# Expert stage of a two-block model: float32 matmuls become three split products of 512 columns, 63 blocks instead of 64, and gathers skip padding

## The edit

Each float32 operand of the expert stage is split into a high part (ScalarE's copy to fp32r) and a low part (VectorE's difference), and each product is the sum of three fp32r products: high with high, high with low, low with high. Gate and up lie side by side, so that one product covers 512 columns. Weights are loaded into two raw buffers, freed by the split, and two pairs of split buffers feed TensorE. The stage runs 63 blocks. The route stage marks padding rows with token 2048 and unused blocks with expert 32; both are out of bounds, and the gathers move nothing for them. The whole row buffer is set to zero once.

```diff
-NBLK = 2 * S // P + NE
+NBLK = 2 * S // P + NE - 1
...
-                nc.vector.memset(zero[:], 0)
+                nc.vector.memset(absent[:], S)
...
-                chain.link(nc.vector.tensor_scalar(be[:], be[:], float(NE - 1), float(P), ALU.min, ALU.mult))
+                chain.link(nc.vector.tensor_scalar(be[:], be[:], float(P), None, ALU.mult))
...
-        wg = st.sb("wg", [P, NB, KD * DE])
-        wu = st.sb("wu", [P, NB, KD * DE])
-        wd = st.sb("wd", [P, NB, KE * D])
-        xT = st.sb("xT", [P, 2, KD, P])
+        wr = st.sb("wr", [P, 2, 2, GU])
+        wh = st.sb("wh", [P, 2, 2, GU], F32R)
+        wl = st.sb("wl", [P, 2, 2, GU], F32R)
+        wd = st.sb("wd", [P, 2, KE * D])
+        wdh = st.sb("wdh", [P, 2, KE * D], F32R)
+        wdl = st.sb("wdl", [P, 2, KE * D], F32R)
+        xh = st.sb("xh", [P, 2, KD, P], F32R)
+        xl = st.sb("xl", [P, 2, KD, P], F32R)
...
+                def down(n, k, free):
+                    freed, loaded, at = ahead(pool, n - 1, n + 1, n)
+                    if free or k >= 2:
+                        pool.wait_ge(dlo_ready, freed)
+                        nc.gpsimd.tensor_tensor(none[:, 1:2], none[:, 0:1], none[:, 0:1], ALU.add)
+                    nc.gpsimd.tensor_tensor(dx[:, k:k + 1], wi[:, bass.ds(at, 1)], none[:, 0:1], ALU.add).then_inc(dx_ready, 1)
+                    pool.wait_ge(dx_ready, loaded)
+                    nc.gpsimd.tensor_tensor(none[:, 2:3], none[:, 0:1], none[:, 0:1], ALU.add)
+                    weights = bass.IndirectOffsetOnAxis(dx[:, k:k + 1], 0)
+                    pool.indirect_dma_start(wd[:, k % 2], None, views["wd"], weights, bounds_check=NE * P - 1,
+                                            oob_is_err=False).then_inc(wd_loaded[k % 2], 16)
 
                 def load(n, k, free):
-
+                    freed, split, loaded, at = ahead(pool, n - (NB - 1), PARTS * n - PARTS, n + 1, n)
                     if free:
-                        pool.wait_ge(y_done, n - (NB - 1))
-                    nc.gpsimd.tensor_tensor(ix[:, k, 0:1], rt[:, bass.ds(n, 1)], none[:, 0:1], ALU.add)
-                    nc.gpsimd.tensor_tensor(ix[:, k, 1:2], wi[:, bass.ds(n, 1)], none[:, 0:1], ALU.add).then_inc(ix_ready, 1)
-                    pool.wait_ge(ix_ready, n + 1)
-                    nc.gpsimd.tensor_tensor(none[:, 1:2], none[:, 0:1], none[:, 0:1], ALU.add)
+                        pool.wait_ge(t_done, freed)
+                        nc.gpsimd.tensor_tensor(none[:, 3:4], none[:, 0:1], none[:, 0:1], ALU.add)
+                    nc.gpsimd.tensor_tensor(ix[:, k, 0:1], rt[:, bass.ds(at, 1)], none[:, 0:1], ALU.add)
+                    nc.gpsimd.tensor_tensor(ix[:, k, 1:2], wi[:, bass.ds(at, 1)], none[:, 0:1], ALU.add).then_inc(ix_ready, 1)
+                    pool.wait_ge(ix_ready, loaded)
+                    nc.gpsimd.tensor_tensor(none[:, 4:5], none[:, 0:1], none[:, 0:1], ALU.add)
                     rows = bass.IndirectOffsetOnAxis(ix[:, k, 0:1], 0)
                     weights = bass.IndirectOffsetOnAxis(ix[:, k, 1:2], 0)
-                    pool.indirect_dma_start(x[:, k], None, d["hf"], rows).then_inc(x_loaded[k], 16)
-                    pool.indirect_dma_start(wg[:, k], None, views["wg"], weights).then_inc(gu_loaded[k], 16)
-                    pool.indirect_dma_start(wu[:, k], None, views["wu"], weights).then_inc(gu_loaded[k], 16)
-                    pool.indirect_dma_start(wd[:, k], None, views["wd"], weights).then_inc(wd_loaded[k], 16)
+                    pool.indirect_dma_start(x[:, k], None, d["hf"], rows, bounds_check=S - 1,
+                                            oob_is_err=False).then_inc(x_loaded[k], 16)
+                    if free or k >= 2:
+                        pool.wait_ge(lo_ready, split)
+                        nc.gpsimd.tensor_tensor(none[:, 5:6], none[:, 0:1], none[:, 0:1], ALU.add)
+                    for q, name in enumerate(("wg", "wu")):
+                        pool.indirect_dma_start(wr[:, k % 2, q], None, views[name], weights, bounds_check=NE * P - 1,
+                                                oob_is_err=False).then_inc(gu_loaded[k % 2], 16)
 
                 for k in range(NB):
                     load(k, k, False)
-                with pool.Fori(1, NBLK // NB) as i:
+                    if k:
+                        down(k - 1, k - 1, False)
+                down(NB - 1, NB - 1, False)
...
-                def gate_up(n, b, m):
+                def gate_up(n, b):
                     k = b % 2
-                    pe.wait_ge(gu_loaded[b], 32 * m)
-                    pe.wait_ge(xT_a, n + 1)
-                    pe.wait_ge(xT_v, n + 1)
-
-                    for q, w in enumerate((wg, wu)):
-                        for kd in range(KD):
-                            mm = nc.tensor.matmul(psG[k][:, q], xT[:, k, kd], w[:, b, kd * DE:(kd + 1) * DE],
-                                                  start=(kd == 0), stop=(kd == KD - 1))
+                    pe.wait_ge(hi_ready, PARTS * n + PARTS)
+                    pe.wait_ge(lo_ready, PARTS * n + PARTS)
+                    pe.wait_ge(xh_ready, n + 1)
+                    pe.wait_ge(xl_ready, n + 1)
+                    for kd in range(KD):
+                        high = wh[:, k, :, kd * DE:(kd + 1) * DE]
+                        low = wl[:, k, :, kd * DE:(kd + 1) * DE]
+                        nc.tensor.matmul(psG[k][:], xh[:, k, kd], high, start=(kd == 0), stop=False)
+                        nc.tensor.matmul(psG[k][:], xh[:, k, kd], low, start=False, stop=False)
+                        mm = nc.tensor.matmul(psG[k][:], xl[:, k, kd], high, start=False, stop=(kd == KD - 1))
                     mm.then_inc(g_done, 1)
...
                     for half in range(2):
+                        out = psY[:, half * 512:(half + 1) * 512]
                         for j in range(KE):
-                            mm = nc.tensor.matmul(psY[:, half * 512:(half + 1) * 512], aT[:, j],
-                                                  wd[:, b, j * D + half * 512:j * D + (half + 1) * 512],
-                                                  start=(j == 0), stop=(j == KE - 1))
+                            cols = slice(j * D + half * 512, j * D + (half + 1) * 512)
+                            nc.tensor.matmul(out, ah[:, j], wdh[:, b % 2, cols], start=(j == 0), stop=False)
+                            nc.tensor.matmul(out, ah[:, j], wdl[:, b % 2, cols], start=False, stop=False)
+                            mm = nc.tensor.matmul(out, al[:, j], wdh[:, b % 2, cols], start=False, stop=(j == KE - 1))
                     mm.then_inc(y_done, 1)
...
+                def highs(n, b, m):
+                    act.wait_ge(gu_loaded[b % 2], 32 * m)
+                    for q in range(2):
+                        nc.scalar.copy(wh[:, b % 2, q], wr[:, b % 2, q]).then_inc(hi_ready, 1)
+
+                def high_down(n, b, m):
+                    act.wait_ge(wd_loaded[b % 2], 16 * m)
+                    nc.scalar.copy(wdh[:, b % 2], wd[:, b % 2]).then_inc(dhi_ready, 1)
+
+                def a_turned(n):
+                    act.wait_ge(at_done, n + 1)
+                    nc.scalar.copy(ah[:], psA[:]).then_inc(ah_ready, 1)
+
                 def turned(n, k):
                     act.wait_ge(t_done, n + 1)
-                    nc.scalar.copy(xT[:, k, KD // 2:KD], psT[:, KD // 2:KD]).then_inc(xT_a, 1)
+                    nc.scalar.copy(xh[:, k], psT[:]).then_inc(xh_ready, 1)
...
+                def step(n, b, i):
+                    left = NBLK - n if isinstance(n, int) else NB
+                    a_turned(n)
+                    if left > 1:
+                        high_down(n + 1, b + 1, 2 * i + 1 + (b + 1) // 2)
+                    if left > 2:
+                        highs(n + 2, b, 2 * i + 2 + b // 2)
+                    if left > 1:
+                        exps(n + 1, (b + 1) % 2)
+                    if left > 2:
+                        turned(n + 2, b % 2)
+                    back(n, b % 2, 2 * i + b // 2 + 1)
...
+                nc.vector.memset(x[:], 0.0).then_inc(x_set, 1)
...
+                def lows(n, b):
+                    for q in range(2):
+                        dve.wait_ge(hi_ready, PARTS * n + q + 1)
+                        nc.vector.tensor_tensor(wl[:, b % 2, q], wr[:, b % 2, q], wh[:, b % 2, q],
+                                                ALU.subtract).then_inc(lo_ready, 1)
+
                 def turned(n, k):
-                    dve.wait_ge(t_done, n + 1)
-                    nc.vector.tensor_copy(xT[:, k, 0:KD // 2], psT[:, 0:KD // 2]).then_inc(xT_v, 1)
+                    dve.wait_ge(xh_ready, n + 1)
+                    nc.vector.tensor_tensor(xl[:, k], psT[:], xh[:, k], ALU.subtract).then_inc(xl_ready, 1)
...
+                def low_down(n, b):
+                    dve.wait_ge(dhi_ready, n + 1)
```

(150 more changed lines are left out.)

## What the kernel has to compute

```python
nb = P // MOE_BLK                       # 64 blocks of 128 rows
row_tok = jnp.full((P,), T, jnp.int32).at[dest].set(flat_tok[order])
block_e = jnp.minimum(jnp.searchsorted(pad_ends, jnp.arange(nb) * MOE_BLK, side='right'), N_EXPERTS - 1)
x_rows = x_pad[row_tok].reshape(nb, MOE_BLK, D)

def expert(args):
    xb, e = args                        # 128x1024, w_g and w_u 1024x256, w_d 256x1024
    return (jax.nn.silu(xb @ w_g[e]) * (xb @ w_u[e])) @ w_d[e]

y = lax.map(expert, (x_rows, block_e)).reshape(P, D)
out = jnp.zeros((T + 1, D)).at[row_tok].add(y * row_w[:, None])[:T]
```

## Baseline

| what | value |
|---|---|
| time, median of 3 | 5796.84 us (5794.6 to 5806.87) |
| span of the profiled execution | 5793.5 us |
| TensorE matmul busy over the span | 4702.5 us (81%) |
| VectorE, ScalarE busy | 2544.3 us (44%), 1792.3 us (31%) |
| GpSimd busy | 885.5 us (15%) |
| DMA traffic over the span | 585.82 MB, mean 101 GB/s |
| DMA traffic, 4700 to 5450 us | 268.00 MB, mean 357 GB/s |
| expert stage | about 4696 to 5446 us of the span |

### Profiler output for the unedited kernel

One profiled execution on the slowest core, in us unless ns is written; L12 is line 12 of the kernel. 1 busy time (PEld: TensorE's weight loads), 2 busy tenths in 40 slices (PEclk: granted clock), 3 DMA queues, 4 the chain that ended last, 5 costly groups with the idle time before them and its releaser, 6 DMA issues. The chain is left out here.

```text
span 5793.5 us, 60370 instructions
## 1 busy us (share of the span) xinstructions
PE 4702.5 (81%) x19045; PEld 3173.1 (55%) x19045; DVE 2544.3 (44%) x4044; ACT 1792.3 (31%) x3683; POOL 885.5 (15%) x933
## 2 busy tenths in 40 slices
PE   7999778789999795996555999934459749999688
PEld 4554432256666585884102666634448637777466
DVE  4444139955555432103595455435543412222255
ACT  1111010067777522223211445412222111221255
POOL 0000100000000010000001222116620043333110
PEclk9999775589999897998655777767779579999899
DMA  3111211010000152113412110022234259999632
GB/s 115 50 51 44 100 49 29 8 20 11 9 11 9 70 174 101 61 51 103 103 33 46 36 36 21 7 55 76 76 104 167 75 211 364 369 363 366 252 120 96
DMA packets 243255, 585.82 MB, mean 101 GB/s; under 512 B 64635, under 2 KB 121099, under 8 KB 214353
## 3 DMA queue, kind: packets, MB, share of 16 engines
q1 hardware_dynamic: 193341, 311.84, 17.2%
q0 software_dynamic: 49824, 272.92, 12.8%
HBM read 452.48 MB, written 132.19 MB: 101 GB/s over the span
## 5 line engine op out<-in xcount | busy, mean ns | idle before, releaser
L700 PE MATMUL M_ps<-M_kb,M_qb 64*128 64x512 bf16 (+3 forms) x1088 | 412.4, 503 | 228.3 <-DVE M_mx L728 91.2
L859 DVE TENSOR_TENSOR C_el<-C_e,C_eh 128x512 fp32r<-128x512 f32 (+1 forms) x544 | 374.4, 690 | 364.6 <-ACT C_eh L891 364.6
L332 PE MATMUL A_psG<-A_w,A_uT 128*128 128x512 f32 (+1 forms) x1312 | 516.0, 553 | 14.4 <-DVE A_w L372 6.3
L728 DVE TENSOR_REDUCE M_mx<-M_ps 128x1032 f32 (+1 forms) x320 | 381.9, 1227 | 44.7 <-PE M_ps L700 29.0
L890 ACT ACTIVATE C_e<-C_psS 128x512 f32<-128x512 f32 (+1 forms) x544 | 325.8, 599 | 240.6 <-PE C_psS L911 240.5
L700 PEld LDWEIGHTS M_ps<-M_kb,M_qb 64*128 64x128 bf16 (+1 forms) x1088 | 94.3, 118 | 545.6 <-DVE M_mx L728 264.0
L332 PEld LDWEIGHTS A_psG<-A_w,A_uT 128*128 128x128 f32 x1312 | 249.0, 192 | 260.0 <-issue 252.4
L891 ACT ACTIVATE C_eh<-C_psS 128x512 fp32r<-128x512 f32 (+1 forms) x544 | 321.8, 592 | 0.0
L2826 DVE COPY X_xT<-X_psT 128x512 f32<-128x512 f32 x64 | 44.2, 691 | 488.0 <-PE X_psT L2724 488.0
L909 PE MATMUL C_psS<-C_qh,C_kh 65*128 65x512 f32 (+1 forms) x544 | 221.2, 407 | 37.4 <-DVE C_ql L838 30.6
L2735 PE MATMUL X_psG<-X_wg,X_xT 128*128 128x256 f32 x1024 | 233.7, 382 | 5.0 <-DMA X_wu<-in_w_up_e,X_ix 4.8
(11 more groups left out here) (491 smaller groups left out, 9694.5 us busy)
## 6 DMA issues: line engine op xcount, KB each, us to landing
y<-X_y SPq DMA_DIRECT2D x64, 512.0 KB, 4.6
L_xs<-xm SPq DMA_DIRECT2D x64, 256.0 KB, 3.6
A_x<-in_x SPq DMA_DIRECT2D x16, 512.0 KB, 4.6
A_w<-in_w_in SPq DMA_DIRECT2D x4, 2048.0 KB, 18.1
gates<-A_gs SPq DMA_DIRECT2D x16, 512.0 KB, 2.7
O_mixed<-attn SPq DMA_DIRECT2D x32, 256.0 KB, 3.8
O_gt<-gates SPq DMA_DIRECT2D x16, 512.0 KB, 4.6
O_rs<-in_x SPq DMA_DIRECT2D x16, 512.0 KB, 3.3
```

Source lines behind the costliest of these rows:

```text
L332: m = nc.tensor.matmul(psG[g][:, 0:width], uT[:, k, kd], w[:, kd, c0:c0 + width], start=(kd == 0), stop=(kd == KD - 1))
L700: mm = nc.tensor.matmul(ps[slot][:, c:c + w], qb[:, k, t * P:(t + 1) * P], kb[:, k, k0 + c:k0 + c + w], start=True, stop=True)
L728: nc.vector.reduce_max(mx[:, at, piece], ps[slot][:, 0:kw], AX_X).then_inc(m_done, 1)
L859: nc.vector.tensor_tensor(el[0:rows, slot], e[0:rows, slot], eh[0:rows, slot], ALU.subtract).then_inc(el_done, 1)
```

## A guess before measuring

Transfers were to bound used blocks, VectorE's chain unused ones: 47 x 11.4 + 16 x 10.8 = 709 us against 730; first block 3 us more, last steps 6 less. So 24 us off 5796.8: 5773 us, range 5730 to 5818.

## Measured

Change in run time: +0.67%.

The changed kernel takes 5838.17 us (5836.7 to 5839.09) against 5796.84 us before. The ratio is 1.0067, with an interval of 1.0049 to 1.0085: slower by some 40 us. The span of the profiled execution is 5835.2 us. From the first load of the expert stage to the first load of the stage behind it pass 804.7 us (4689.54 to 5494.27), before 757.2 us (4696.20 to 5453.44); the stage also began 6.7 us earlier, and the stages around it differ by no more than that.

The account below looks back on a forecast made before the run.

Parts of the forecast that it names:

- TensorE leaves the path: Expert stage: 12 triples of split products at 0.70 us cost 8.4 us, with transposes about 9.8 us a block, no longer bounding.
- VectorE's chain of 10.8 us: Dependent chain of an expert-stage step: transposes and high copy 1 us, down copy 2, three differences 6.9, gating 0.9.
- A difference of 2048 columns: VectorE's 128x2048 subtraction in the expert stage: some 2.3 us each, three a block.
- A used block takes 11.4 us: Expert-stage block with an expert: 4.0 MB moved in 10.9 us, taken as 11.4 us for down weights just in time or late.
- An unused block takes 10.8 us: The 16 expert-stage blocks without an expert go at the length of the dependent chain, 10.8 us each.
- The strongest way to the slow side: Expert stage: load, high copy and differences run in sequence, used blocks 12.3 us, ending about 5815 us; chance of slower overall 0.24.
- 47 used blocks, and the skipping saves little where it matters: Expert stage: about 47 of 63 blocks have an expert, and each still moves 4.0 MB instead of 4.2 MB.
- The first block costs 3 us more: Start of the expert stage: the first block's splits add some 3 us.
- full clock: TensorE in the expert stage: three split products of 512 columns were put at 0.70 us.

## Looking back

### Why the prediction was wrong

The prediction was 5773 us, 24 us faster; the kernel took 5838.17 us, 41 us slower.

The main cause: VectorE's differences of 128x2048, raw weights minus high part, read two inputs from SBUF, and while one runs, GpSimd's next instruction stands still until it ends. GpSimd has four gathers and eight tiny index operations to do for each block, among 6.9 us of such differences, so the gather of the down weights goes out late and the whole step waits for it. With the high part in these differences replaced by a constant in PSUM (which leaves its subtraction out) and all else kept, at the same 2.28 us each, the kernel took 5786.2 us instead of 5838.2; with the index operations taken out instead it took 5786.2 us as well. These 52 us are more than the whole loss of 41 us. Once the index operations are out, the order of the gathers costs as much again: the down weights stand behind the 2 MB of the next block and behind its wait for free buffers. With both the index operations out and the down gather first, the kernel took 5730.7 us (ratio 0.9895 to the kernel before); with the down gather first alone 5819.8 us.

Point by point:

- *TensorE leaves the path, VectorE's chain of 10.8 us takes its place.* Right, once the gathers are on time. Three products of 512 columns and the transposes left gaps in TensorE (84% busy). An unused block took 10.74 us where nothing held GpSimd, and 10.31 us without index operations and with the down gather first, so the chain was put some 0.5 us too long. A difference of 2048 columns was forecast at 2.3 us and measured 2.28.
- *A used block takes 11.4 us.* This step failed: 12.52 us, which over 48 blocks is 54 us. The prediction counted the bytes and the length of VectorE's chain, and said that the down weights come just in time or late, but took the moment of their issue as given. It had no term for GpSimd at all, the engine that VectorE stops. With the stop taken away, by the constant in PSUM, a used block took 11.60 us, so the 11.4 us were near for gathers that go out unheld. In the expert stage the trace before could not show the stop: its VectorE only copies from PSUM or reads PSUM beside SBUF, and the down gather never took over 947 ns. An earlier stage of the same trace (tiles L_) did show it in small, and it could have been seen:

```profile
3921.46 0.70 DVE L2282 TENSOR_TENSOR L_cst<-L_cst,L_gc 128x516 f32<-128x516 f32 x1
3921.47 1.82 POOL L2149 TENSOR_TENSOR L_ct<-L_ct 128x512 f32<-128x512 f32 x1
3923.24 1.26 POOL L2150 TENSOR_TENSOR L_ct<-L_ct 128x512 f32<-128x512 f32 x1
```

  GpSimd's sum that starts with a VectorE instruction of two SBUF inputs takes 1.82 us, the like one behind it 1.26.
- *An unused block takes 10.8 us.* It took 11.69 us, for the same reason: even a gather that moves nothing must be issued in time. That is 13 us over 15 blocks.
- *The strongest way to the slow side: two raw buffers leave the queue empty between bursts, 12.3 us a block.* The price was near (12.52 us), the mechanism was not: with the same two buffers the queue was full at 385 GB/s and a block took 10.45 us, once the gathers were issued early.
- *47 used blocks, and the skipping saves little where it matters.* Nearly right: 48 were used, the used blocks ran at 12.5 us with and without the skipping, and all of it is worth about 11 us. Beside float32 products it was worth nothing (5799.4 against 5796.6 us).
- *The first block costs 3 us more.* Mis-sized: from the stage's first load to the first gate product pass 25.4 us (4689.54 to 4714.9), before 14.8 us, so 11 us more. The splits between the weights' arrival (4707.17) and the product take 7.7 us of it, and the first gather goes out 2.2 us later, as GpSimd waits for the zeroing of the row buffer, for which the forecast had no term. The three sizes that were too small, 54, 13 and 8 us, come to 75 us against the 65 that were missed; the stage began 6.7 us earlier in the profiled run.

The Trainium skill, "SBUF — State Buffer", section "Who interferes with whom", says that a VectorE instruction with two SBUF inputs contends with a GpSimd instruction that reads SBUF, and that the one that started second is blocked until the first ends. The trace agrees: operations of 0.20 us became 2.24 us and ended with VectorE's instruction. In the earlier stage shown above both directions occur: there a VectorE instruction of 0.69 us took 1.64 us when it started behind a GpSimd one (3916.17 us of the trace before). The same section has it that such instructions (`tensor_tensor`) did not stall GpSimd's DMAs in a probe. Here the measurement differs, and it decides: the issue of an indirect down gather took up to 3.11 us, and never over 1.01 us once one input came from PSUM. That it is the reading of its indices from SBUF that is held was not isolated.

### What to carry to other kernels

Before splitting operands on VectorE, look at what GpSimd does beside it: here two SBUF inputs in a 2.29 us instruction stopped GpSimd until its end, and tiny index operations that met such instructions passed at one per VectorE instruction. Keep GpSimd's program to the gathers alone, issue each as soon as its own buffer is free and in the order in which the data are needed, and check the issue times in the trace before blaming buffers or bandwidth. When the bounding engine is relieved, ask of every transfer not only how long it takes but who issues it and what that engine waits for.

### What the runs showed of the hardware

- Held time is not proportional: GpSimd's small operation waits for the end of the VectorE instruction that runs, whatever is left of it (1.39, 2.24, 2.13 us for the same work of 0.2 us). In the stage these eight operations came to 327 us instead of 95 us in the kernel whose differences read PSUM.
- The two remedies are worth more together than apart: by the ratios to the kernel before, the down gather put first gave 0.3% of the time, the index operations taken out 0.8%, both 1.7%.
- TensorE's granted clock was 0.91 of full speed (2.4 GHz) on average over the used blocks of the changed kernel, and 1.00 in the run without index operations and with the down gather first, in which it was busy 93%. After an idle stretch of 4.2 us (to 5023.50 us) its gate products start 0.43 us apart, the 1.2 GHz level; in the middle of a busy stretch (from 5002.4 us) 0.23 us. The prediction had taken full clock. How much of the loss the lower clock adds to the waits that come with it was not separated.
- The 16 DMA engines moved 385 GB/s at a share of 1.00 with these gathers and stores in the run with both remedies, more than the 366 GB/s at 96% of the kernel before.
